# A hybrid decoder layer on eight cores: loads laid out by partition, and one load of x held back for the output weights

## The chip, the cores and the metric

The kernel runs on the 8 cores of one Trainium2 chip. Each core computes one of the 8 sequences of the batch and exchanges nothing with the others. The metric is the device time of the slowest core in microseconds (us), as a median over runs: 670.33 us before the change (3 runs, 669.57 to 670.59).

## What is computed

One decoder layer on x of shape (8, 2048, 1024). All head groups read one input projection; the sum goes through one output projection and a layer norm:

```
proj = x @ w_in                                # 1024 -> 5120
x_m, z_m, q_a, k_a, v_a, z_a, q_c, z_c = split(proj, 1024, 1024, 512 x 6)
x_conv = silu(causal_conv(x_m))                # 4 taps
out_m  = (norm(mlstm(x_conv, x_m)) * g + skip * x_conv) * silu(z_m)   # 4 heads of 256
out_a  = moba(rotary(q_a), rotary(k_a), v_a) * silu(z_a)  # blocks of 256, own + top 3 past
out_c  = softmax(q_c @ k_mem / sqrt(128)) @ v_mem * silu(z_c)         # 256 memory tokens
x      = LayerNorm(2**0.25 * x + [out_m | out_a | out_c] @ w_out)
```

k_mem and v_mem are the halves of mem @ w_mem_kv. Inputs and output are float32; the kernel multiplies in bf16 and accumulates in float32.

## The kernel before

**Tiles.** The 2048 tokens of a core are four tiles of 512. The transposed x (xT, features on the partitions) comes in by tiles of 1 MB as bf16 into two buffers `X[0]`, `X[1]`. The weights of the input projection come in by groups of 512 columns, 1 MB each as bf16, into three buffers `WR`. The output weights (`WO`, 4 MB) are first cast once in HBM (`wob_s`, 8 pieces, event "castwo") and later loaded plain in four parts of 1 MB (event "ldwo", signals `d_wo[0]` to `d_wo[3]`).

**Passes.** Each tile of x is read twice. In the first pass (n = 0 to 3 in `load_x`) it is projected to xm, zm, k and v, and the mLSTM chunks run along with it. In the second (n = 4 to 7) it is projected to q, qc, za and zc for the two attentions. n = 6 is the third tile in the second pass. After each pair of tiles the weight buffers are filled with the next group. The memory keys and values (km, vm) lie between the passes. Output projection (event "O", line 881) and layer norm of a tile run beside the attention of the next.

**Order.** `make_plan()` writes one list of events by hand and by weaving lists according to estimated durations. Each engine walks this list and takes its own events, so the instruction order on every engine is fixed at build time; semaphores only delay it. Two engines issue transfers. GpSimd (POOL in the profile), whose queue is q0, issues all loads that cast from float32 to bf16: xT, w_in, w_kv, memT and the casts of w_out. It also does rotations (L1491), copies of the mLSTM state (L1497) and gating (L1504). SyncE (SP), whose queue is q1, issues the plain ones: rows of x, small constants, positions, `trig_s` (rotary tables parked in HBM), `catm_s` (mLSTM outputs parked in HBM), the four parts of `WO`, and the output y. A wait in front of a load holds everything behind it on that engine.

**Lines.** L1451 issues every load of GpSimd; L1456 to L1476 hold the waits for a free buffer. TensorE's projections are L670, L672, L674 (vm) and L676, the convolution L687, the scores L798 to L811, the weighted values L834 and the output projection L881. VectorE evacuates q and k with the rotary factors at L1146 to L1148. L1647 loads a part of `WO`; part 3 waits until the last tile of `catm_s` has been stored. All inputs lie in HBM as the host hands them over, row by row: the 8 rows of 512 that one partition takes of a group are 8 runs of 2 KB, 128 rows apart.

Of the kernel before, what the change touches and what calls it, by code (L numbers as in the profile page):

```python
# [7 lines left out]
BF16 = mybir.dt.bfloat16  # L8
# [5 lines left out]
P = 128  # L14
NT = 2048
DM = 1024
INW = 5120
# [335 lines left out]
def build_nc(counts):  # L353
    nc = bass.Bass("TRN2", target_bir_lowering=False)

    def din(name, shape, dt=F32):
        return nc.dram_tensor(name, list(shape), dt, kind="ExternalInput").ap()

    xT_d = din("xT", [DM, NT])
    x_d = din("x", [NT, DM])  # L360
    memT_d = din("memT", [DM, 256])
    pos_d = din("pos", [1, NT], I32)
    w_in_d = din("w_in", [DM, INW])
    w_kv_d = din("w_kv", [DM, 1024])
    w_out_d = din("w_out", [2048, DM])
    convw_d = din("convw", [P, 8, 4])
    convb_d = din("convb", [P, 8])
    bd_d = din("w_bd", [P, 5, 32])
# [7 lines left out]
    y_d = nc.dram_tensor("y", [NT, DM], F32, kind="ExternalOutput").ap()  # L376
    catm_d = nc.dram_tensor("catm_s", [4, P, 8, 512], BF16, kind="Internal").ap()
    trig_d = nc.dram_tensor("trig_s", [4, P, 1024], F32, kind="Internal").ap()
    wob_d = nc.dram_tensor("wob_s", [P, 16, 1024], BF16, kind="Internal").ap()

    w_in_v = w_in_d.rearrange("(kc p) n -> p kc n", p=P)
    w_kv_v = w_kv_d.rearrange("(kc p) n -> p kc n", p=P)
    w_out_v = w_out_d.rearrange("(kc p) n -> p kc n", p=P)
    xT_v = xT_d.rearrange("(kc p) t -> p kc t", p=P)
    memT_v = memT_d.rearrange("(kc p) t -> p kc t", p=P)

    PLAN, WL, SLOT, ITEMS, HEADS = make_plan()
    W_COL = {"xm": 0, "zm": 1024, "q": 2048, "k": 2560, "v": 3072, "za": 3584, "qc": 4096, "zc": 4608}

    with ExitStack() as es:  # L390
        ARENA_BYTES = 206 * 1024 - 4544
# [88 lines left out]
        MEMT = view(84224, [P, 8, 256])  # L480
# [157 lines left out]
        with nc.Block() as block:  # L638
# [808 lines left out]
            def _(pool):  # L1447
                w = Waits(pool)

                def load(s, label, dst, src):  # L1450
                    pool.dma_start(out=dst, in_=src).then_inc(*s.inc(*label))  # L1451

# [3 lines left out]
                def load_weights(g):  # L1456
                    kind, part, j = WL[g]
                    if g >= 3:
                        k0, p0, j0 = WL[max(k for k in range(g) if SLOT[k] == SLOT[g])]
                        w.wait_ge(*bank.is_full((k0, 1 if k0 == "vm" else 4 * p0 + 3, j0 if k0 in ("km", "vm") else 2 * j0 + 1)))  # L1460
                    if (kind, j) == ("zc", 1):
                        w.wait_ge(*bank.is_free(("o", 15, 1)))
                    if kind in ("km", "vm"):
                        src = w_kv_v[:, :, 0:512] if kind == "km" else w_kv_v[:, :, 512:1024]
                    else:
                        src = w_in_v[:, :, W_COL[kind] + 512 * part:W_COL[kind] + 512 * part + 512]
                    load(d_w[SLOT[g]], (g,), WR[SLOT[g]][:], src)

                def load_x(n):
                    if n >= 2:  # L1470
                        if n < 6:
                            w.wait_ge(*bank.is_full(("v", 3, n - 2)))
                        else:
                            w.wait_ge(*bank.is_full(("za", 3, n - 6)))
                            w.wait_ge(*bank.is_full(("zc", 3, n - 6)))
                    load(d_x[n % 2], (n,), X[n % 2][:], xT_v[:, :, 512 * (n % 4):512 * (n % 4) + 512])  # L1476

                def rotate(kind, c, j):
                    key = (kind, c, j)
# [24 lines left out]
                        pool.tensor_tensor(CATM[j % 2][:, c, :], TG[:, ec, :], CATM[j % 2][:, c, :], ALU.mult).then_inc(*outm.inc(j, h, ec))  # L1504

                def load_first(g, k):
                    load(d_w0[g][k], ("w",), WR[g][:, 4 * k:4 * k + 4, :], w_in_v[:, 4 * k:4 * k + 4, 512 * g:512 * g + 512])

                load(d_x0[0], ("x",), X[0][:, 0:4, :], xT_v[:, 0:4, 0:512])
                load_first(0, 0)  # L1510
                pool.memset(BDM, 1.0).then_inc(*consts.inc("one", "bdm"))
                w.wait_ge(*consts["one", "bdm"])
# [1 line left out]
                pool.affine_select(out=blocks, in_=blocks, pattern=[[-4, 32], [0, 4]], compare_op=ALU.is_ge, fill=0.0, base=0, channel_multiplier=1).then_inc(*consts.inc("bdm0"))  # L1514
                w.wait_ge(*consts["bdm0"])
                pool.affine_select(out=blocks, in_=blocks, pattern=[[4, 32], [0, 4]], compare_op=ALU.is_ge, fill=0.0, base=3, channel_multiplier=-1).then_inc(*consts.inc("bdm"))
                load(d_x0[1], ("x",), X[0][:, 4:8, :], xT_v[:, 4:8, 0:512])
                load_first(0, 1)
                pool.memset(ident[:], 1.0).then_inc(*consts.inc("one", "ident"))
                w.wait_ge(*consts["one", "ident"])  # L1520
# [25 lines left out]
                for ev in PLAN:  # L1546
                    kind, a = ev[0], ev[1:]
                    if kind == "ldw":
                        load_weights(*a)
                    elif kind == "ldx":  # L1550
                        load_x(*a)
                    elif kind == "pj" and a[3] == 3 and a[0] in ("q", "k"):
                        rotate(*a[0:3])
                    elif kind == "cb":
                        m_copy(*a)
                    elif kind == "tr":
                        gated_out(*a)
                    elif kind == "kmb":
                        w.wait_ge(*bank.is_full(("vm", 1, 0)))
                        w.wait_ge(*bank.is_full(("tr", 3, 3)))  # L1560
                        w.wait_ge(*outm[3, 3, 1])
                        pool.memset(SELT[0], 0.0).then_inc(*pads.inc("selt0"))
                        pool.memset(SELT[1], 0.0).then_inc(*pads.inc("selt"))
                    elif kind == "ldm":
                        w.wait_ge(*bank.is_full(("U", 11, 3)))
                        w.wait_ge(*halo[3])
                        load(d_mem, ("mem",), MEMT[:], memT_v)
                        pool.memset(VM[:, :, :, 128:130], 2.0).then_inc(*pads.inc("vm"))
                    elif kind == "castwo":
                        load(d_wos[a[0] // 4], a, wob_d[:, 2 * a[0]:2 * a[0] + 2, :], w_out_v[:, 2 * a[0]:2 * a[0] + 2, :])  # L1570

            @block.sync
            def _(sp):
# [59 lines left out]
                for ev in PLAN:  # L1633
                    kind, a = ev[0], ev[1:]
                    if kind == "ldwo":
# [8 lines left out]
                            w.wait_ge(*hnv[3])  # L1644
                        else:
                            w.wait_ge(*d_cats[3])
                        sp.dma_start(out=WO[:, k0:k0 + 4, :], in_=wob_d[:, k0:k0 + 4, :]).then_inc(*d_wo[part].inc("w"))  # L1647
                    elif kind == "pos0":
                        w.wait_ge(*d_x[1][1])
                        load_pos(0)  # L1650
# [32 lines left out]
    return build_nc(counts)  # L1683


def _prep_shared(inp):
    f = np.float32
    sh = {}
    sh["w_in"] = np.ascontiguousarray(inp["w_in"], dtype=f)
    sh["w_kv"] = np.ascontiguousarray(inp["w_mem_kv"], dtype=f)  # L1690
    sh["w_out"] = np.ascontiguousarray(inp["w_out"], dtype=f)
    sh["convw"] = np.ascontiguousarray(np.asarray(inp["mlstm_conv_w"], dtype=f).T.reshape(8, P, 4).transpose(1, 0, 2))
    sh["convb"] = np.ascontiguousarray(np.asarray(inp["mlstm_conv_b"], dtype=f).reshape(8, P).T)

# [19 lines left out]
def _in_maps(inp, cores):  # L1714
    sh = _prep_shared(inp)
    x = np.asarray(inp["x"], dtype=np.float32)
    mem = np.asarray(inp["mem"], dtype=np.float32)
    pos = np.asarray(inp["positions"], dtype=np.int32)
    maps = []
    for b in cores:  # L1720
        m = dict(sh)
        m["x"] = np.ascontiguousarray(x[b])
        m["xT"] = np.ascontiguousarray(x[b].T)
        m["memT"] = np.ascontiguousarray(mem[b].T)
        m["pos"] = np.ascontiguousarray(pos[b].reshape(1, NT))
        maps.append(m)
    return maps
# [7 lines left out]
```

## Time and profile before

| What | Value |
|---|---|
| median of 3 runs | 670.33 us |
| profiled execution | 669.63 us |
| its span (slowest core, 6) | 668.1 us |
| spans of the 8 cores | 662.0 to 668.1 us |
| TensorE busy | 620.4 us, 93% |
| VectorE busy | 419.2 us, 63% |
| ScalarE busy | 349.7 us, 52% |
| GpSimd busy | 162.0 us, 24% |
| q0, GpSimd's transfers | 34464 packets, 36.18 MB, 41.5% of 16 engines |
| q1, SyncE's transfers | 9792 packets, 36.16 MB, 16.2% |

The profile is one execution, so its rows are set against 669.63 us. Sizes in MB are what lands; a load that casts reads twice as much. Shares of a DMA queue are the time that its packets took, over 16 engines; packets overlap a little, so shares above 1 occur. "PEclk" is the granted TensorE clock: 1.00 is 2.4 GHz, 0.50 is 1.2 GHz. "Landing" is the time from issue to the last byte.

### The profile page before, as it was taken

The page shows a single profiled execution, that of the slowest core. Times are in us where ns is not written, and L with a number is a line of the kernel's source. Part 1 is how long each engine was busy: PE and PEld are TensorE (multiplying, and loading weights), DVE is VectorE, ACT ScalarE, POOL GpSimd, SP SyncE. Part 2 cuts the span into 40 slices and gives each one's busy share as a digit, 9 for nine tenths or more (in the row PEclk, how much of TensorE's full clock was granted, in tenths as well). Part 3 has the DMA queues.
Part 4 walks back from the last instruction along what each step waited for, and adds up shares of the span by engine and source line. Part 5 has one row for each costly group of instructions (what it writes and reads, how often), then busy time and mean ns, then how long its engine had stood idle before and what let it go on. Part 6 is the DMA issues. An engine that isn't in the chain of part 4 may idle for free.

```text
span 668.1 us, 14026 instructions; the slowest of 8 cores (662.0 to 668.1 us)
## 1 busy us (share of the span) xinstructions
PE 620.4 (93%) x4336; PEld 347.9 (52%) x4416; DVE 419.2 (63%) x972; ACT 349.7 (52%) x670; POOL 162.0 (24%) x201
## 2 busy tenths in 40 slices
PE   3999999899899999997897998999999999999995
PEld 2455556455555565653443554554455555555542
DVE  5216557897668667986467668867443647343576
ACT  0466448375769775632256754441666455566400
POOL 8002123474125323773127110024000000000000
PEclk9999999999999999997899999999999999999998
DMA  9955639369987477689934999325401223111322
GB/s 111 169 83 66 109 36 139 40 76 177 120 139 102 127 94 98 85 140 186 187 43 112 268 231 179 124 92 95 64 1 64 98 94 127 65 64 65 127 95 95
DMA packets 44328, 73.25 MB, mean 110 GB/s; under 512 B 2528, under 2 KB 34400, under 8 KB 42720
## 3 DMA queue, kind: packets, MB, share of 16 engines
q0 software_dynamic: 34464, 36.18, 41.5%
q1 hardware_dynamic: 9792, 36.16, 16.2%
q8 instruction: 39, 0.64, 0.4%
q14 instruction: 33, 0.27, 0.1%
HBM read 93.83 MB, written 18.87 MB: 169 GB/s over the span
## 4 chain that ended last, share of the span: by engine, by line
PE 76%; DVE 6%; DMA 6%; issue 5%; ACT 4%; POOL 1%; DVEq 0%; ACTq 0%; POOLq 0%
PE ps L676 25%; PE ps L881 15%; PE ps L670 8%; PE ps L834 5%; DMA arena<-xT 4%; PE ps L687 4%; PE ps L798 4%; PE ps L800 3%; DMA arena<-w_in 2%; PE ps L764 2%; PE ps L752 1%; DVE arena L1326 1%; PE ps L846 1%; PE ps L730 1%; PE ps L742 1%
## 5 line engine op out<-in xcount | busy, mean ns | idle before, releaser
L676 PE MATMUL ps<-arena 128*128 128x512 bf16 x863 | 228.5, 384 | 7.8 <-DMA arena<-w_in 3.2
L1051 ACT ACTIVATE arena<-ps 128x512 bf16<-128x512 f32 (+1 forms) x176 | 100.9, 578 | 90.1 <-PE ps L800 36.5
L881 PE MATMUL ps<-arena 128*128 128x512 bf16 x493 | 122.3, 379 | 0.9 <-issue 0.2
L676 PEld LDWEIGHTS ps<-arena 128*128 128x128 bf16 x896 | 82.6, 99 | 63.3 <-issue 10.7
L670 PE MATMUL ps<-arena 128*128 128x512 bf16 x368 | 99.9, 379 | 4.9 <-DMA arena<-w_in 2.9
L881 PEld LDWEIGHTS ps<-arena 128*128 128x128 bf16 x512 | 47.9, 98 | 47.0 <-issue 0.2
L1491 POOL TENSOR_TENSOR arena<-arena 128x512 bf16<-128x512 f32 x32 | 40.6, 1267 | 125.3 <-DVE arena L1148 125.2
L834 PEld LDWEIGHTS ps<-arena 128*128 128x128 bf16 x672 | 51.0, 98 | 34.5 <-issue 1.8
L1249 DVE SCALAR_TENSOR_TENSOR arena<-arena,ps 128x257 f32<-128x257 f32 x120 | 52.5, 480 | 24.4 <-PE ps L752 23.7
L834 PE MATMUL ps<-arena 128*128 128x129 bf16 x672 | 66.6, 220 | 0.9 <-ACT arena L1051 0.8
L1497 POOL CAST arena<-arena 128x514 bf16<-128x514 f32 x60 | 37.3, 624 | 80.5 <-PE ps L764 72.1
L1007 ACT CAST arena<-ps 128x512 bf16<-128x512 f32 x64 | 37.0, 588 | 32.4 <-PE ps L730 23.3
L1355 DVE SCALAR_TENSOR_TENSOR arena<-arena,ps 128x512 f32<-128x512 f32 x32 | 21.9, 685 | 48.4 <-PE ps L881 47.6
L961 ACT CAST arena<-ps 128x512 bf16<-128x512 f32 (+1 forms) x60 | 34.5, 579 | 30.7 <-PE ps L676 24.1
L670 PEld LDWEIGHTS ps<-arena 128*128 128x128 bf16 x384 | 33.9, 97 | 28.9 <-issue 4.6
L798 PE MATMUL ps<-arena 128*128 128x512 bf16 (+1 forms) x121 | 45.0, 372 | 2.7 <-DVE arena L1326 2.7
L1168 DVE SCALAR_TENSOR_TENSOR arena<-arena,ps 128x512 bf16<-128x512 f32 x32 | 21.8, 687 | 37.1 <-ACT arena L940 37.1
L1023 ACT COPY arena<-ps 128x257 f32<-128x257 f32 x64 | 23.8, 371 | 38.4 <-PE ps L764 33.2
L1504 POOL TENSOR_TENSOR arena<-arena 128x512 bf16<-128x512 f32 x32 | 37.1, 1180 | 18.7 <-DVE arena L1297 18.6
L1451 POOL DMA_DIRECT2D arena<-w_in x22 | 19.4, 880 | 79.3 <-PE ps L676 51.7
L1326 DVE SCALAR_TENSOR_TENSOR arena<-ps,arena 128x128 bf16<-128x128 f32 x128 | 36.0, 344 | 1.2
L1239 DVE SCALAR_TENSOR_TENSOR arena<-ps,arena,triT 128x128 bf16<-128x128 f32 x64 | 22.2, 347 | 20.2 <-PE ps L742 20.0
(153 smaller groups left out, 927.3 us busy)
## 6 DMA issues: line engine op xcount, KB each, us to landing
arena<-w_in POOLq DMA_DIRECT2D x18, 1024.0 KB, 13.0
arena<-x SPq DMA_DIRECT2D x16, 512.0 KB, 4.0
arena<-xT POOLq DMA_DIRECT2D x7, 1024.0 KB, 24.9
y<-arena SPq DMA_DIRECT2D x14, 512.0 KB, 2.7
wob_s<-w_out POOLq DMA_DIRECT2D x8, 512.0 KB, 10.4
catm_s<-arena SPq DMA_DIRECT2D x4, 1024.0 KB, 12.3
arena<-wob_s SPq DMA_DIRECT2D x4, 1024.0 KB, 11.4
arena<-catm_s SPq DMA_DIRECT2D x4, 1024.0 KB, 7.1
```

Source lines behind the costliest of these rows:

```text
L670: mm = pe.matmul(ps[b][:], X[j % 2][:, kc, sl128[c]], WR[sl][:, kc, :], start=kc == 0, stop=kc == 7)
L676: mm = pe.matmul(ps[b][:], WR[sl][:, kc, cs], X[xslot(kind, j)[1]][:, kc, :], start=kc == 0, stop=kc == 7)
L798: mm = pe.matmul(ps[b][:, lo:512], KA[:, h, sl128[kc]], qa[:, h, lo:512], start=True, stop=not (selw or own))
L834: mm = pe.matmul(ps[b][:, o:o + 129], E[:, idx % 4, lo + k * P:lo + (k + 1) * P], v, start=quarter % 2 == 0 and (idx, kc) == first, stop=q ...
L881: mm = pe.matmul(ps[b][:], src, WO[:, kc, half * 512:(half + 1) * 512], start=kc == 0, stop=kc == 11)
L1007: act.copy(dst, src).then_inc(*bank.freed(("U", i, u)))
L1051: act.activation(out=E[:, idx % 4, lo:hi], in_=ps[BANK["s", idx]][:, lo:hi], func=AF.Exp, scale=SC128).then_inc(*bank.freed(("s", idx)))
L1249: dve.scalar_tensor_tensor(C32[:, h, dc, 0:257], C32[:, h, dc, 0:257], WX[i // 4 % 2][:, 48 + n:49 + n], ps[BANK["D", i, h, dc]][:, 0:257] ...
L1326: stt = dve.scalar_tensor_tensor(ON[:, g % 2, sl128[quarter]], views[b][:, quarter % 2, 0:128], RD[:, g % 2, quarter:quarter + 1], Z[T][:, ...
L1491: pool.tensor_tensor(dst, RT1, RT2, ALU.add).then_inc(*rot.inc(*key))
L1497: pool.tensor_copy(CBF[:, h, :, 0:257], C32[:, h, :, 0:257]).then_inc(*cbf.inc(i, h))
L1504: pool.tensor_tensor(CATM[j % 2][:, c, :], TG[:, ec, :], CATM[j % 2][:, c, :], ALU.mult).then_inc(*outm.inc(j, h, ec))
```

## The change

The host hands xT, memT, w_in, w_kv and w_out over in another layout: what one partition takes of a load lies together. A 1 MB load has one run of 16 KB per partition in HBM (8 KB in bf16 on chip) where it had eight of 2 KB. The first loads take half of such a run. memT has one run of 8 KB, a piece of w_out 8 KB (4 KB in `wob_s`) instead of two rows of 4 KB. Bytes, the number of transfers and the engines that issue them stay. The loads of `WO` name the same addresses in a flat form. Second, `load_x(6)` waits for `d_wo[3]`.

```diff
-    xT_d = din("xT", [DM, NT])
+    xT_d = din("xT", [4, P, 8 * 512])
-    memT_d = din("memT", [DM, 256])
+    memT_d = din("memT", [P, 8 * 256])
-    w_in_d = din("w_in", [DM, INW])
-    w_kv_d = din("w_kv", [DM, 1024])
-    w_out_d = din("w_out", [2048, DM])
+    w_in_d = din("w_in", [INW // 512, P, 8 * 512])
+    w_kv_d = din("w_kv", [2, P, 8 * 512])
+    w_out_d = din("w_out", [P, 16 * DM])
...
+                def flat(t):
+                    return t.rearrange("p a b -> p (a b)")
...
                     if kind in ("km", "vm"):
-                        src = w_kv_v[:, :, 0:512] if kind == "km" else w_kv_v[:, :, 512:1024]
+                        src = w_kv_d[0 if kind == "km" else 1]
                     else:
-                        src = w_in_v[:, :, W_COL[kind] + 512 * part:W_COL[kind] + 512 * part + 512]
-                    load(d_w[SLOT[g]], (g,), WR[SLOT[g]][:], src)
+                        src = w_in_d[W_GROUP[kind] + part]
+                    load(d_w[SLOT[g]], (g,), flat(WR[SLOT[g]]), src)
...
                             w.wait_ge(*bank.is_full(("zc", 3, n - 6)))
-                    load(d_x[n % 2], (n,), X[n % 2][:], xT_v[:, :, 512 * (n % 4):512 * (n % 4) + 512])
+                        if n == 6:
+                            w.wait_ge(*d_wo[3]["w"])
+                    load(d_x[n % 2], (n,), flat(X[n % 2]), xT_d[n % 4])
...
-                    load(d_w0[g][k], ("w",), WR[g][:, 4 * k:4 * k + 4, :], w_in_v[:, 4 * k:4 * k + 4, 512 * g:512 * g + 512])
+                    load(d_w0[g][k], ("w",), flat(WR[g])[:, 2048 * k:2048 * k + 2048], w_in_d[g][:, 2048 * k:2048 * k + 2048])
-                load(d_x0[0], ("x",), X[0][:, 0:4, :], xT_v[:, 0:4, 0:512])
+                load(d_x0[0], ("x",), flat(X[0])[:, 0:2048], xT_d[0][:, 0:2048])
...
-                        load(d_wos[a[0] // 4], a, wob_d[:, 2 * a[0]:2 * a[0] + 2, :], w_out_v[:, 2 * a[0]:2 * a[0] + 2, :])
+                        load(d_wos[a[0] // 4], a, wob_d[:, 2048 * a[0]:2048 * a[0] + 2048], w_out_d[:, 2048 * a[0]:2048 * a[0] + 2048])
...
+def _grouped(a, n):
+    a = np.asarray(a, dtype=np.float32)
+    kc = a.shape[0] // P
+    a = a.reshape(kc, P, a.shape[1] // n, n).transpose(2, 1, 0, 3)
+    return np.ascontiguousarray(a.reshape(a.shape[0], P, kc * n))
```

## Rows read from the trace of the kernel before

**Rows 1.** Cores: span, mean granted TensorE clock.

```profile
core 0: 662.8 us, clock 0.990
...
core 4: 667.3 us, clock 0.984
...
core 6: 668.1 us, clock 0.990
```

**Rows 2.** The page, core 6: parts 1, 3 and 6.

```profile
PE 620.4 (93%) x4336; PEld 347.9 (52%) x4416; DVE 419.2 (63%) x972; ACT 349.7 (52%) x670; POOL 162.0 (24%) x201
...
q0 software_dynamic: 34464, 36.18, 41.5%
...
arena<-wob_s SPq DMA_DIRECT2D x4, 1024.0 KB, 11.4
```

**Rows 3.** Chain that ended last, in order of time: start us, us, what.

```profile
2.50 11.60 DMA arena<-w_in
14.34 9.77 PE ps L676 x33
...
296.25 29.51 DMA arena<-xT
...
330.23 2.59 PE ps L676 x12
```

**Rows 4.** Waits of PE, core 6: us in total, times, longest us.

```profile
PE ps L674 <- DMA arena<-w_kv: 4.4, 1, 4.4
...
PE ps L670 <- DMA arena<-w_in: 2.9, 2, 2.7
PE ps L676 <- DMA arena<-xT: 2.8, 1, 2.8
```

**Rows 5.** Windows, core 6: busy us (count) by engine, PEclk, DMA share, GB/s.

```profile
327.00:329.00 2.00, 2.00 (x7) 0.82 (x6) 1.04 (x2) 0.00 (x0) 0.00 (x0) 0.50 1.17 173
329.00:331.00 2.00, 2.00 (x10) 1.06 (x9) 1.20 (x2) 0.62 (x2) 0.00 (x0) 0.75 1.20 167
```

**Rows 6.** DMA view, 290 to 326: queues (packets, MB, share), issues (KB, us to landing).

```profile
q0 software_dynamic: 3444, 3.48, 74.7%
q1 hardware_dynamic: 576, 3.15, 28.3%
...
arena<-w_kv POOLq DMA_DIRECT2D x1, 1024.0 KB, 16.4
...
catm_s<-arena SPq DMA_DIRECT2D x1, 1024.0 KB, 12.5
```

**Rows 7.** Line 1451, GpSimd's issues: duration ns min/median/max.

```profile
L1451 POOL DMA_DIRECT2D arena<-w_in x22: 747/896/948, 2.5 to 466.8; - x22
...
L1451 POOL DMA_DIRECT2D wob_s<-w_out x8: 679/718/750, 140.4 to 320.9; - x8
```

**Rows 8.** DMA queue q0, 466.8 to 478.8 (a lone load).

```profile
q0 software_dynamic: 1040, 1.05, 58.1%
```

**Rows 9.** DMA queue q0, 140.4 to 148.4 (a cast of w_out).

```profile
q0 software_dynamic: 295, 0.55, 58.4%
```

**Rows 10.** DMA traffic, 290.3 to 310.3, by slices of 0.5 us.

```profile
GB/s 0 0 115 213 418 305 98 152 172 102 84 203 139 41 115 154 125 131 199 281 371 354 350 352 229 213 141 176 148 160 221 180 170 121 100 125 61 92 119 131
```

**Rows 11.** Timeline of GpSimd, core 6: start us, us, instruction, [idle before].

```profile
290.34 0.94 POOL L1451 DMA_DIRECT2D arena<-w_kv  x1
...
437.81 1.26 POOL L1491 TENSOR_TENSOR arena<-arena 128x512 bf16<-128x512 f32 x1 [44.29 <-DVE arena L1148]
```

**Rows 12.** DMA issue on core 0 at 289.9: KB, us to landing.

```profile
arena<-w_kv POOLq DMA_DIRECT2D x1, 1024.0 KB, 10.4
```

**Rows 13.** Timeline of PE, core 6.

```profile
307.03 1.86 PE L674 MATMUL ps<-arena 128*128 128x512 bf16 x4 [4.35 <-DMA arena<-w_kv]
```

**Rows 14.** Timeline of PE, core 0.

```profile
305.66 0.59 PE L674 MATMUL ps<-arena 128*128 128x512 bf16 x2 [1.08 <-DVE arena L1148]
...
322.80 0.59 PE L676 MATMUL ps<-arena 128*128 128x512 bf16 x2 [2.73 <-DMA arena<-xT]
```

**Rows 15.** Timeline of SyncE, core 6.

```profile
381.29 0.32 SPq L1647 DMA_DIRECT2D arena<-wob_s  x1
```

More of the change, by code:

```diff
@@ L378, in build_nc @@
     trig_d = nc.dram_tensor("trig_s", [4, P, 1024], F32, kind="Internal").ap()
[L379 to L385, printed above, removed]
+    wob_d = nc.dram_tensor("wob_s", [P, 16 * 1024], BF16, kind="Internal").ap()
     PLAN, WL, SLOT, ITEMS, HEADS = make_plan()
-    W_COL = {"xm": 0, "zm": 1024, "q": 2048, "k": 2560, "v": 3072, "za": 3584, "qc": 4096, "zc": 4608}
+    W_GROUP = {"xm": 0, "zm": 2, "q": 4, "k": 5, "v": 6, "za": 7, "qc": 8, "zc": 9}
     with ExitStack() as es:
@@ L1516, in _ @@
                 pool.affine_select(out=blocks, in_=blocks, pattern=[[4, 32], [0, 4]], compare_op=ALU.is_ge, fill=0.0, base=3, channel_multiplier=-1).then_inc(*consts.inc("bdm"))
-                load(d_x0[1], ("x",), X[0][:, 4:8, :], xT_v[:, 4:8, 0:512])
+                load(d_x0[1], ("x",), flat(X[0])[:, 2048:4096], xT_d[0][:, 2048:4096])
                 load_first(0, 1)
@@ L1566, in _ @@
                         w.wait_ge(*halo[3])
-                        load(d_mem, ("mem",), MEMT[:], memT_v)
+                        load(d_mem, ("mem",), flat(MEMT), memT_d)
                         pool.memset(VM[:, :, :, 128:130], 2.0).then_inc(*pads.inc("vm"))
                     elif kind == "castwo":
-                        load(d_wos[a[0] // 4], a, wob_d[:, 2 * a[0]:2 * a[0] + 2, :], w_out_v[:, 2 * a[0]:2 * a[0] + 2, :])
+                        load(d_wos[a[0] // 4], a, wob_d[:, 2048 * a[0]:2048 * a[0] + 2048], w_out_d[:, 2048 * a[0]:2048 * a[0] + 2048])
             @block.sync
@@ L1646, in _ @@
                             w.wait_ge(*d_cats[3])
-                        sp.dma_start(out=WO[:, k0:k0 + 4, :], in_=wob_d[:, k0:k0 + 4, :]).then_inc(*d_wo[part].inc("w"))
+                        sp.dma_start(out=WO[:, k0:k0 + 4, :].rearrange("p a b -> p (a b)"), in_=wob_d[:, 1024 * k0:1024 * k0 + 4096]).then_inc(*d_wo[part].inc("w"))
                     elif kind == "pos0":
@@ L1688, in _prep_shared @@
     sh = {}
-    sh["w_in"] = np.ascontiguousarray(inp["w_in"], dtype=f)
-    sh["w_kv"] = np.ascontiguousarray(inp["w_mem_kv"], dtype=f)
-    sh["w_out"] = np.ascontiguousarray(inp["w_out"], dtype=f)
+    sh["w_in"] = _grouped(inp["w_in"], 512)
+    sh["w_kv"] = _grouped(inp["w_mem_kv"], 512)
+    sh["w_out"] = _grouped(inp["w_out"], 1024)[0]
     sh["convw"] = np.ascontiguousarray(np.asarray(inp["mlstm_conv_w"], dtype=f).T.reshape(8, P, 4).transpose(1, 0, 2))
@@ L1722, in _in_maps @@
         m["x"] = np.ascontiguousarray(x[b])
-        m["xT"] = np.ascontiguousarray(x[b].T)
-        m["memT"] = np.ascontiguousarray(mem[b].T)
+        m["xT"] = _grouped(x[b].T, 512)
+        m["memT"] = _grouped(mem[b].T, 256)[0]
         m["pos"] = np.ascontiguousarray(pos[b].reshape(1, NT))
```

## The prediction

> **What bounds the kernel now.** I read the cores first. The eight spans run from 662.0 to 668.1 us and fall in two groups, one like core 0 at 662.8, one like cores 4 and 6 at 667.3 and 668.1 [rows 1]. The time is that of the slowest. The page gives TensorE (PE) 620.4 us of 668.1, 93% [rows 2]. It is the bound, and a gain can only come from its idle time and from stretches at a lower clock. The chain that ended last is almost all PE, with two long DMA pieces: 11.60 us of w_in at the start and 29.51 us of xT from 296.25 [rows 3]. The waits of PE say the same in another way: w_kv 4.4, w_in 2.9, xT 2.8 us [rows 4]. Each was a load from GpSimd's queue q0. The windows show what follows the last: the granted clock is 0.50 from 327 to 329 and 0.75 to 331, the 1.2 GHz level instead of 2.4 for 3 of 4 us, after PE had stood still [rows 5]. That costs 1.0 + 0.5 = 1.5 us.
>
> So I look at q0. From 290 to 326 it moved 3444 packets in 74.7% of 16 engines' time: 0.747 x 36 x 16 / 3444 = 0.125 us per packet, one run of 512 elements, 2 KB read and 1 KB written. A 1 MB load has 64 of them on each engine, so 8.0 us. The queue of SyncE (q1) took 0.283 x 36 x 16 / 576 = 0.283 us for a packet of 3.15 MB / 576 = 5.5 KB, so 51.7 ns per KB with nothing cast [rows 6].
>
> **Part by part: the layout.** 27 loads of 1 MB, 6 of the first halves and memT have 1024 or 512 runs each; afterwards each has 128, one per partition. The 8 casts of w_out go from 256 to 128. q0 has 34464 packets, which is 27 x 1024 + 6 x 512 + 1024 + 8 x 256 + 42 x 16 exactly, the last term one per engine and transfer [rows 2]; it would have 42 x (128 + 16) = 6048. No engine instruction is added or taken away. GpSimd's issue takes 0.896 us for a load of mostly 1024 runs and 0.718 for 256 [rows 7]; that slope makes 0.2 us less per load. It waits on PE in its queue anyhow, so this counts only as 0.2 us earlier landing.
>
> What does a byte cost after it? From below: a cast packet reads 2 bytes for each byte that lands, and long plain packets cost 51.7 ns per KB, so 103 ns per KB landed and 6.6 us per MB. From above in the sense of no gain: 8.0 us. A load that ran alone at 466.8 has 0.581 x 12 x 16 / 1040 = 0.107 us per packet, 6.9 us per MB, with 1 KB packets [rows 8], so the packet's size is at best a part of the 8.0. The cast of w_out, whose packets are twice as long, took 0.584 x 8 x 16 / 295 = 0.253 us, no better per byte [rows 9]. It writes to HBM, though, which the loads don't. A worse cost can't be excluded either: no cast packet of 8 KB is in this trace, and the doubled one is 1% dearer per byte than 0.125. I take 6.6, since the nearest row in packet length, q1's, is that, and keep 8.0 as one end and 9 to 10 as the other.
>
> Second, who gets the engines. At 299 to 303 the traffic rises to 350 GB/s [rows 10] while catm's spill, landed 12.5 us after its issue, is in flight, and w_kv, issued at 290.34 [rows 11], lands 16.4 us after issue [rows 6]. On core 0 it took 10.4 [rows 12]. A spill with 8 KB packets beside 1 KB packets gets most of the engines' time. With 8 KB landing per packet on both sides the cast load gets a half of the turns, and as it reads 16 KB in each, more than half of the time. The Trainium skill, "DMA: Bandwidth & Descriptors", section "Queues, rings and completion order", says that each engine goes round its queues packet by packet; by that the share shifts to q0 as just said, and the trace (350 GB/s in the middle of a load whose own rate is near 150) agrees.
>
> *w_kv.* PE goes on at 307.03 after 4.35 us, so it wants it at 302.7 [rows 13]. With core 0's 10.4 us it would land at 300.7, with the shorter transfer at 299. The 4.4 us go. But what is late next is seen on core 0: PE there waits 1.08 us for VectorE's L1148 in the middle of these matmuls, and wants xT at 322.80 - 2.73 = 320.1 [rows 14]; with 0.4 us allowed for core 6's later place, 320.5. That is the new want time of xT.
>
> *xT.* It landed at 296.25 + 29.51 = 325.8. Three loads lie in the queue up to it: 3 x (8.0 - 6.6) = 4.2 us earlier. Of the last 1 MB part of the output weights, issued in this stretch and landing beside xT (the page's median for such a part is 11.4 us [rows 2]), I put half behind xT by the new share: 32 KB x 51.7 ns per engine = 1.7 us. Issue 0.2. So 319.7, just ahead of 320.5: PE goes on at 320.5 instead of 326.0 (0.2 after the landing), 5.5 us. The clock loss of 1.5 us after that stall goes with it. The bounds: no faster bytes, only the turns, 323.9, a stall of 3.4 us and the clock loss kept on some cores; all faster, 5.5 + 1.5 plus some half a microsecond of issue.
>
> *Start.* PE's first projection waits until 14.34 for two half loads in a row [rows 3]. 1 MB x 1.4 = 1.4 us, less what the small loads of SyncE hold: 1.2. Ends 0 and 2.5. The chain has 33 matmuls in 9.77 us there, 0.30 us each against 2.59 / 12 = 0.216 later in the same chain [rows 3]; that slow opening comes whenever PE begins, so it shifts and stays.
>
> *w_in later* (2.9 us in two waits [rows 4]): 1.4 + 0.2 and the better share against a trig load beside it give about 2.5, with ends 0 and 2.9.
>
> **The added wait.** The x tile n = 6 waits for d_wo[3], which SyncE issues at 381.29 [rows 15] and which needs some 11.4 us [rows 2]: GpSimd stands until 392.7 at the latest. Behind it in its queue are two w_in loads, xT's next tile and then nothing until the rotation at 437.81, before which it idles 44.29 us [rows 11]. That rotation follows the first projection that reads the late tile, which at its pace between attention work begins some 5 us before, near 433 (an estimate). Three loads at 8.0 us from 392.7, with 2 us to start, end at 418.7: cover 14 us, cost 0. If the queue were so slow that this cover went, each us beyond it would be one of PE. In return the output weights and catm's tiles come in without a cast load beside them and land earlier. PE has no wait for either among its waits today, so 0 again, bounds 1 us gained and 0.5 lost. The casts of w_out land long before their use, 0.
>
> **The sum.** Core 6: 1.2 + 5.5 + 1.5 + 2.5 = 10.7, so 668.1 - 10.7 = 657.4. Core 4 [rows 1], taken without the last term since I count on that wait only where I see it: 667.3 - 8.2 = 659.1. Core 0 loses the start and its 2.73 us wait for xT [rows 14]: 662.8 - 3.9 = 658.9. The slowest is at 659.1. The profiled execution took 669.63 for a span of 668.1, 1.5 outside it, so 660.6. It lay 0.7 under the median of the three runs, 670.33, which I add back: 661.3.
>
> **Rivals.** *B, the turns alone.* Bytes cost 8.0 as before. w_kv comes in time, xT at 323.9, start unchanged. PE gains 326.0 - 323.9 = 2.1 us at xT, 1.5 at the clock if the shorter wait leaves it alone, 0.2 in issue: 3.8, so 666.5. For it: the lone load's 6.9 us with short packets, and the w_out casts. The Trainium skill speaks for it too: "DMA: Bandwidth & Descriptors", "Specifications", sets full rate from 512 B a piece upwards, and the runs of 2 KB are above that already. By this rule alone the layout gives nothing per byte; the lone load agrees in part. Against it: q0's packets in crowded stretches cost 17% more than alone.
>
> *C, nothing happens.* The runs are cut into small packets again by whoever makes the descriptors, so neither bytes nor turns change, and the wait is covered: 670.3. Against it: SyncE's 1 MB transfers, with rows equally long, go as 8 KB packets (5.5 KB is the mean over them and shorter ones [rows 6]), so long rows stay whole there.
>
> *D, slower: long cast packets cost more per byte.* One engine then reads 16 KB and writes one partition's 8 KB in a row, with less overlap. At 10 us per MB the two opening half loads, 1 MB, are 2 us later, xT lands at 325.8 + 6.0 - 1.9 = 329.9, 3.9 later than the resumption at 326.0 even after the turns, and the later w_in 1 us later: 2 + 3.9 + 1 = 6.9, so 677.2. It decides from about 8.6 us per MB, where xT's three loads eat up what the turns gave. Against it: q1's long packets show no such loss.
>
> *E, further:* the start at its good end, 1.3 us more, w_in's 2.5 us on every core and PE's wait of 1.08 us for VectorE [rows 14] too: 661.3 - 1.3 - 2.5 - 1.1 = 656.4. For it: this stretch's crowd is thinned as a whole. Against it: PE's other waits are not for transfers.
>
> **Numbers.** Forecast 0.46 (658 to 664), B 0.26 (664 to 668.5), C 0.08, D 0.09, E 0.11. About 0.2%, 1.3 us, is what a measurement can tell from no change. B's upper edge is still faster than that. Faster 0.83, same 0.08, slower 0.09. The range leaves out D, C and the tails of B and E: 656 to 668.
>
> **What would show it.** q0 with 6048 packets (C: 34464). Its share divided by packets: 0.83 us for 8 KB if 6.6 us per MB, 1.0 in B, over 1.07 in D. No w_kv wait of PE. A wait for xT under 1 us, in B about 3. First projection near 13.1. No half clock after 320. The wait for d_wo[3] in GpSimd's queue, with no wait of PE between 390 and 440. Wrong would be: a w_kv wait that stays, a new wait of PE for a SyncE load (trig, pos, wob_s) that gave up its turns, or VectorE's chain at 302 to 312 growing into what the load no longer hides.

## The result, and the profile after

The changed kernel takes 668.16 us in the median of 19 runs, the kernel before, run beside it, 670.19 us. The ratio is 0.997 with a 95% interval of 0.9956 to 0.9983: faster, by 0.3% where I had forecast 1.3%. The time lies just outside the range of 656 to 668. Medians are over all executions, while ratios leave out those in which some cores ran long at a lower granted clock.

The profiled execution took 669.01 us. Its cores (span, mean granted clock) stand against [rows 1]:

```profile
core 4: 657.1 us, clock 0.991
core 5: 667.5 us, clock 0.986
core 6: 664.8 us, clock 0.988
```

Core 4 is 10.2 us shorter than core 4 of before, more than the 8.2 that I had summed for it, but that is no hit: in another execution of the same kernel core 4 took 666.6. Core 5 is where core 6 had been, and the slowest core is the time. The page (core 5), parts 1, 3:

```profile
PE 626.4 (94%) x4416; PEld 348.4 (52%) x4416; DVE 419.1 (63%) x972; ACT 350.3 (52%) x670; POOL 151.1 (23%) x201
...
q0 software_dynamic: 6048, 36.18, 33.7%
q1 hardware_dynamic: 9792, 36.16, 16.4%
```

6048 packets in place of 34464 [rows 2], to the packet what the layout was to do. Next the DMA view from 290 to 326 on core 5 (queues: packets, MB, share; issues: KB, us to landing), against [rows 6]:

```profile
q0 software_dynamic: 517, 3.84, 67.9%
q1 hardware_dynamic: 514, 2.77, 23.8%
...
arena<-w_kv POOLq DMA_DIRECT2D x1, 1024.0 KB, 13.4
...
catm_s<-arena SPq DMA_DIRECT2D x1, 1024.0 KB, 14.2
arena<-xT POOLq DMA_DIRECT2D x1, 1024.0 KB, 22.5
arena<-wob_s SPq DMA_DIRECT2D x1, 1024.0 KB, 18.0
```

The x load lands 22.5 us after its issue at 296.42, at 318.9. Before it was 29.5 [rows 3]. A queue's share times 36 us is its time on 16 engines: q0 took 0.747 x 36 / 3.48 = 7.7 us per MB before [rows 6] and takes 0.679 x 36 / 3.84 = 6.4 now. An MB of these rows is a million bytes; a load of 1024 KB has 1.05 of them, so that is 8.1 and 6.7 us per load. In the same rows SyncE's transfers have become slower: catm's spill 14.2 instead of 12.5.

The waits of PE on core 5 (us in total, times, longest) against [rows 4]:

```profile
PE ps L792 <- DVE arena L1349: 4.2, 1, 4.2
PE ps L670 <- DMA arena<-w_in: 4.1, 2, 2.8
...
PE ps L754 <- DVE arena L1142: 1.3, 1, 1.3
...
PE ps L668 <- DVE arena L1142: 1.1, 1, 1.1
```

The waits for w_kv, for xT and for the later w_in are gone. What is left for w_in is at the start. New are 4.2 us behind VectorE's L1349, which adds the rows of x to the output projection, and waits for the rotary factors (L1142), the two longest of them shown. Where in time the gain is made and lost is best read from SyncE's queue, whose instructions are the same in all kernels here. First core 6 of before, then core 5 of after (start us, duration, instruction), the loads of `trig_s` and of the stores of y the first and the third; for core 5 also the row load behind the first store:

```profile
290.52 0.32 SPq L1591 DMA_DIRECT2D arena<-trig_s  x1
...
310.03 0.32 SPq L1591 DMA_DIRECT2D arena<-trig_s  x1
...
344.20 0.32 SPq L1591 DMA_DIRECT2D arena<-trig_s  x1
...
408.37 0.34 SPq L1621 DMA_DIRECT2D y<-arena  x1
...
428.88 0.35 SPq L1621 DMA_DIRECT2D y<-arena  x1
```

```profile
291.04 0.32 SPq L1590 DMA_DIRECT2D arena<-trig_s  x1
...
312.82 0.32 SPq L1590 DMA_DIRECT2D arena<-trig_s  x1
...
339.20 0.32 SPq L1590 DMA_DIRECT2D arena<-trig_s  x1
...
401.61 0.34 SPq L1620 DMA_DIRECT2D y<-arena  x1
412.75 0.33 SPq L1576 DMA_DIRECT2D arena<-x  x1
...
427.98 0.35 SPq L1620 DMA_DIRECT2D y<-arena  x1
```

Core 5 starts 0.5 us behind and is 2.8 behind at the second load of `trig_s`. By the third it is 5.0 ahead, at the first store 6.8 ahead. By the third store it is only 0.9 ahead, and it ends 0.6 ahead. So the gain that I had argued for at 300 to 340 was made, 7.8 us of it, and it was given back at two places: 2.3 us at 291 to 313 and 5.9 us between the first and the third store.

**The second loss.** The row load at 412.75 goes into the buffer that the first store reads, so it waits until that store has landed. GpSimd's, SyncE's and VectorE's rows there:

```profile
380.79 0.59 POOL L1448 DMA_DIRECT2D arena<-xT  x1 [19.82 <-DMA arena<-wob_s]
381.38 0.54 POOL L1448 DMA_DIRECT2D arena<-w_in  x1
384.71 0.53 POOL L1448 DMA_DIRECT2D arena<-w_in  x1 [2.80 <-PE ps L664]
385.23 0.54 POOL L1448 DMA_DIRECT2D arena<-xT  x1
```

```profile
y<-arena SPq DMA_DIRECT2D x1, 512.0 KB, 11.1
```

```profile
417.12 0.69 DVE L1349 SCALAR_TENSOR_TENSOR arena<-arena,ps 128x512 f32<-128x512 f32 x1 [5.22 <-DMA arena<-x]
```

GpSimd stands at `d_wo[3]` for 19.82 us and then issues four cast loads, 4 MB, within 5 us. The store lands 11.1 us after issue. Before, the same store took 7.1 us; on core 4 of after, 5.5. Then the row load is late, VectorE idles 5.22 us, PE 4.2, and the windows (busy us and count by engine, clock, DMA share, GB/s) show what follows a pause:

```profile
400.00:410.00 10.00, 9.35 (x67) 5.03 (x66) 8.42 (x17) 5.00 (x11) 0.00 (x0) 1.00 0.97 207
410.00:420.00 10.00, 5.78 (x30) 2.63 (x29) 4.39 (x10) 1.82 (x4) 0.00 (x0) 0.82 0.44 126
```

PE is busy 5.78 of 10 us at a clock of 0.82.

The eight cores of this execution bear this out. The later the bunch is let go, the nearer it stands to the store and the longer the store takes. On cores 0, 2, 4 and 7 the first held load goes out 23.9 to 25.6 us before the store, the store takes 5.5 to 8.0 us, and the spans are 657.1 to 659.2. On cores 1, 3, 5 and 6 it goes out 20.8 to 22.1 us before, the store takes 8.6 to 11.1 us, and the spans are 661.2 to 667.5.

**The first loss.** VectorE on core 5 waits for the rotary factors:

```profile
298.14 0.69 DVE L1140 TENSOR_TENSOR arena<-ps,arena 128x512 f32<-128x512 f32 x1 [3.75 <-DMA arena<-trig_s]
```

```profile
arena<-trig_s SPq DMA_DIRECT2D x1, 512.0 KB, 6.9
```

The load of `trig_s` took 6.9 us where core 6 of before had 3.4. It is issued at 291.04, 0.2 us behind w_kv. The same four cores are apart here already: `trig_s` lands in 6.8 to 7.0 us on cores 1, 3, 5 and 6, in 4.4 to 5.1 on the others.

### The profile page after: what moved, and what is told of

It is laid out like the page before. It is cut to its first block, busy times and chain, and to the rows that moved or that the text cites. A ratio compares the mean times of both kernels' runs of the same rounds, so it can differ in the third digit from the quotient of the medians.

```text
span 667.5 us, 14107 instructions; the slowest of 8 cores (657.1 to 667.5 us)
## 1 busy us (share of the span) xinstructions
PE 626.4 (94%) x4416; PEld 348.4 (52%) x4416; DVE 419.1 (63%) x972; ACT 350.3 (52%) x670; POOL 151.1 (23%) x201
## 3 DMA queue, kind: packets, MB, share of 16 engines
q0 software_dynamic: 6048, 36.18, 33.7%
## 4 chain that ended last, share of the span: by engine, by line
PE 75%; DVE 8%; DMA 8%; issue 4%; ACT 3%; POOL 1%; DVEq 0%; ACTq 0%; SPq 0%; POOLq 0%
PE ps L670 24%; PE ps L875 15%; PE ps L664 8%; PE ps L828 5%; PE ps L792 4%; PE ps L681 3%; PE ps L794 2%; DMA arena<-w_in 2%; DMA arena<-wg 2%; PE ps L746 2%; PE ps L758 2%; DMA y<-arena 2%; DVE arena L1141 1%; DMA arena<-trig_s 1%; DVE arena L1142 1%
## 5 line engine op out<-in xcount | busy, mean ns | idle before, releaser
L670 PE MATMUL ps<-arena 128*128 128x512 bf16 x896 | 233.8, 383 | 4.1 <-DMA arena<-w_in 4.1
L875 PE MATMUL ps<-arena 128*128 128x512 bf16 x512 | 127.1, 383 | 0.0
L664 PE MATMUL ps<-arena 128*128 128x512 bf16 x384 | 102.9, 379 | 1.0 <-DVE arena L1233 1.0
L1349 DVE SCALAR_TENSOR_TENSOR arena<-arena,ps 128x512 f32<-128x512 f32 x32 | 21.9, 685 | 54.9 <-PE ps L875 49.6
L792 PE MATMUL ps<-arena 128*128 128x512 bf16 (+1 forms) x128 | 48.1, 376 | 6.9 <-DVE arena L1349 4.2
L1017 ACT COPY arena<-ps 128x257 f32<-128x257 f32 x64 | 23.9, 373 | 29.3 <-PE ps L758 18.7
L1140 DVE TENSOR_TENSOR arena<-ps,arena 128x512 f32<-128x512 f32 x32 | 22.1, 689 | 21.4 <-PE ps L670 13.8
L1037 ACT ACTIVATE arena<-arena 128x256 bf16<-128x256 f32 x60 | 31.1, 593 | 5.6 <-DVE arena L1275 3.8
## 6 DMA issues: line engine op xcount, KB each, us to landing
arena<-xT POOLq DMA_DIRECT2D x7, 1024.0 KB, 22.5
```

Of the source, the lines that this page charges most:

```text
L664: mm = pe.matmul(ps[b][:], X[j % 2][:, kc, sl128[c]], WR[sl][:, kc, :], start=kc == 0, stop=kc == 7)
L670: mm = pe.matmul(ps[b][:], WR[sl][:, kc, cs], X[xslot(kind, j)[1]][:, kc, :], start=kc == 0, stop=kc == 7)
L792: mm = pe.matmul(ps[b][:, lo:512], KA[:, h, sl128[kc]], qa[:, h, lo:512], start=True, stop=not (selw or own))
L875: mm = pe.matmul(ps[b][:], src, WO[:, kc, half * 512:(half + 1) * 512], start=kc == 0, stop=kc == 11)
```

## The experiments

Each ran beside the kernel before, and its ratio is to that. After the first result my theory was that the layout alone is good for 1% and that the bunch of cast loads behind the added wait takes it back.

**One: the layout alone, and the wait alone.**

```diff
# e1_layout_only, from the changed kernel
-                        if n == 6:
-                            w.wait_ge(*d_wo[3]["w"])
# e2_wait_only, from the kernel before
+                        if n == 6:
+                            w.wait_ge(*d_wo[3]["w"])
```

> The new layout without the wait for the output weights. Theory T1: the loss of the changed kernel at 401 to 417 us comes from the wait, which bunches four cast loads (4 MB) at 381 to 386 us right ahead of the first store of y; without it the first of them goes at about 361, the queue is shorter by 402, the first store of y takes 7 us or less instead of 11.1 and PE keeps the lead of 7 us: ratio 0.987 to 0.992 (662 to 665 us). Rival T2: the long cast packets alone starve the store: store near 11 us, ratio 0.997 as with the wait. Rival T3: the loss is scatter of the clock on single cores: ratio 0.997 with no wait for rows of x.

> The old layout with the wait added. T1 in its form that needs both, bunch and long packets: short packets leave the store its turns, ratio 0.998 to 1.003. If the bunch alone is enough: the first store of y takes 10 us or more, PE waits 3 to 5 us for VectorE at the first rows, ratio 1.004 to 1.010. T2 and T3: 1.000.

The layout alone: 679.2 us, ratio 1.0106 [1.0085, 1.0126], slower than before. The wait alone: 671.62, 1.0002 [0.9986, 1.0017], nothing. My theory fell. With long pieces everywhere, it is the wait that makes the layout worth anything. What the layout alone costs is in these rows of its slowest core, 0 (675.3 us): PE's largest wait, SyncE's timeline, the landing of the spill.

```profile
PE ps L875 <- DMA arena<-wob_s: 8.9, 1, 8.9
```

```profile
361.70 1.08 SPq L1592 DMA_DIRECT2D catm_s<-arena  x1
...
389.38 0.32 SPq L1644 DMA_DIRECT2D arena<-wob_s  x1
```

```profile
catm_s<-arena SPq DMA_DIRECT2D x1, 1024.0 KB, 27.6
```

The last part of `WO` may be issued only once catm is parked. With cast loads of long packets beside it that spill takes 27.6 us; on core 6 of before it took 17.1 at the same place. The part goes out at 389.38 and PE stands 8.93 us for it. On its fastest core, 1 (656.1 us), the spill took 16.1 and there is no such wait. Over its eight cores that spill took 16.1 to 28.2 us, over those of before 12.3 to 18.3. The added wait keeps the cast load of tile 6 out of that stretch. I had costed it as 0, with at most 1 us gained; between e1 and the changed kernel lie 1.4%, some 9 us.

**Two: the last x tile behind the second row load, and the changed kernel once more.**

```diff
                         if n == 6:
                             w.wait_ge(*d_wo[3]["w"])
+                        if n == 7:                                  # e3_x7_late
+                            w.wait_ge(*d_xr[row_slot(2)][2])
```

> The changed kernel, and the load of the fourth tile of x in the second pass also waits until row tile 2 of x has landed; one of the four bunched loads is taken out of the store's way. T1 and T2: the store of y beside it gets shorter (from 11.1 to about 7 us), the wait of VectorE for a row of x goes, ratio 0.986 to 0.990 (661 to 664 us). The moved load is not needed before 450 us. T3: no change from the changed kernel, 0.997.

> The changed kernel as it is, beside the other three on the same chip: ratio 0.995 to 0.998. All theories say so; it shows on which cores the first store of y is late and whether their spans are the long ones (T1, T2) or not (T3).

667.73 us, 0.9942 [0.9923, 0.9961], beside 668.99, 0.9958 [0.9942, 0.9974] for the unchanged copy: no difference that can be told. The first store was repaired (2.6 to 3.4 us), but the load released then ran into the second: on the slowest core, 4 (666.6 us), it is issued at 415.80, the row load that waits for it only at 424.26, and PE waits 1.8 us. The damage moved by one store. The copy also says that the late store isn't the only way to a long span. Its slowest core, 6 (666.9 us), has it, with 9.6 us; but on core 4 (666.0 us) the first store took 6.0 us, and the core was late before it, with the store issued at 407.08.

**Three: place or length.** Is it that a packet is long, or that its bytes lie together in HBM? `e5_short_near` keeps the pieces as short as before and lays them nearly side by side, `e6_mid_runs` makes them half as long as the change does. Neither has the wait.

```diff
-    w_in_d = din("w_in", [INW // 512, P, 8 * 512])
+    w_in_d = din("w_in", [INW // 512, P, 8, 520])      # e5: 512 of 520 read
+    w_in_d = din("w_in", [INW // 512, P, 4, 1032])     # e6: 1024 of 1032 read
```

> What it does: each load's pieces keep the length they had before (1 to 2 KB read at a time for most loads), but the host lays them nearly side by side in HBM, with a gap of a few elements so that they aren't joined. No added wait. It tells the length of a packet from its place in HBM. Theory of turns (a long packet holds an engine for longer than a plain one, so GpSimd's queue gets a larger share): nothing changes, ratio to the kernel before 0.998 to 1.002, the x load issued at 296.4 lands near 323, the cosine load at 290 lands 3.4 us after its issue, PE has no wait for the last part of the output weights. Theory of place (neighbouring addresses in HBM are read faster): the x load lands near 319, ratio 0.990 to 1.010 as in the runs of the new layout.

> What it does: pieces of half the length between the two layouts (4 KB read at a time), no added wait. A step between the kernel before (spill of catm lands 17.1 us after its issue, ratio 1) and the new layout alone (27.6 us, 1.0106). Theory of turns: all lies between, the spill at 20 to 25 us, the x load of 296 landed at 319 to 323, ratio 0.997 to 1.008. If only the cost of making descriptors counted: all of the gain and loss is there or gone at this length already, so landings equal to one of the two ends.

e5: 671.89 us, 1.0012 [0.9997, 1.0027]. e6: 674.42, 1.0047 [1.0024, 1.007]. The DMA view of e5's slowest core (4) for the same stretch:

```profile
q0 software_dynamic: 3235, 3.26, 68.0%
...
arena<-xT POOLq DMA_DIRECT2D x1, 1024.0 KB, 30.0
```

That is 0.680 x 36 / 3.26 = 7.5 us per MB, 7.7 before, and the x load takes 30.0 us. So place does nothing that can be seen, length does it. A lone load near 467 us says it without a crowd: before 0.581 x 12 / 1.05 = 6.6 us per MB [rows 8], which is the 6.9 us per load of the prediction, and (q0 in 12 us from the issue, first e5, core 4, then after, core 5)

```profile
q0 software_dynamic: 1040, 1.05, 57.0%
```

```profile
q0 software_dynamic: 144, 1.05, 47.4%
```

6.5 and 5.4 us per MB; e1, which differs from e5 in the pieces alone, has 5.4 too. In e6 the byte price is already that of the long pieces (0.638 x 36 / 3.58 = 6.4), while the landings are mostly those of the short ones: `trig_s` beside w_kv 3.2 to 5.0 us over the cores, the spill 12.8 to 20.2, the x load 29.4 on core 0, where PE still waits 4.2 for w_kv and 2.8 for xT. Half the length brings none of the gain at 300 to 340 on its slow cores. That e6 is slower than before has a part that lies earlier: its cores issue the first load of `trig_s` at 292.0 in the median, 290.6 before, and the slowest, core 0, at 296.36, after 7.0 us of waits for w_in at the start. Why, no run here shows.

**Four: short pieces where SyncE is on the path; the last x tile after the stores.** `e7_mixed` has long pieces except for tiles 6 and 7 of x and the groups q, qc, za, zc of the second half, and no wait. `e8_x7_row4` is the changed kernel with a second wait.

```diff
+                    if n >= 6:                                      # e7_mixed
+                        load(d_x[n % 2], (n,), X[n % 2][:], xTs_d[n - 6][:, :, 0:512])
...
+                        if n == 7:                                  # e8_x7_row4
+                            w.wait_ge(*d_xr[row_slot(4)][4])
```

> What it does: the new layout everywhere except for the last two tiles of x of the second half and the four weight groups q, qc, za, zc of the second half, whose pieces stay short; no added wait. Those are the casts that run at 337 to 390, beside the spill of catm and the last part of the output weights. Theory of turns: the gain of 290 to 340 stays (x landed near 319, no wait of PE there), the spill lands about 17 us and the last part of the output weights about 12 us after issue, PE has no wait for it, ratio 0.985 to 0.993. Rival (the loss at 390 comes from transfers being earlier, not longer): the wait of 8.9 us for the last part stays on some cores and the ratio is 1.00 to 1.01.

> What it does: the changed kernel, and its last x tile waits further until the x rows of output tile 4 have landed (about 431). The casts of that tile then stand beside none of the first three stores of y. Theory (the span of the slow cores is set by the first stores and row loads at 401 to 420, which run beside the bunch of casts): no wait of VectorE for x rows over 2 us, no wait of PE at the scores behind it, ratio 0.986 to 0.993. Rival (the slow cores are set by the cosine load at 290, 7 to 8 us in place of 3 to 4): the waits at 401 to 420 go and the ratio stays 0.993 to 0.997. A second rival (the late x tile is itself missed by PE near 440): PE gets a wait for x there, ratio over 1.

e7: 665.98 us, 0.9912 [0.9891, 0.9933]. No core waits for `WO`, the spill takes 18.5 us on core 3 and 12.5 on core 0. So it was the length of the packets beside it, and not the earlier loads, that cost 9 us in e1. e8: 664.54 us, 0.990 [0.988, 0.992], the fastest kernel of this study, by the ratios 0.6% under the copy of the changed one. SyncE and GpSimd on its slowest core, 5 (661.6 us):

```profile
402.56 0.34 SPq L1622 DMA_DIRECT2D y<-arena  x1
...
422.45 0.35 SPq L1622 DMA_DIRECT2D y<-arena  x1
```

```profile
431.04 0.53 POOL L1448 DMA_DIRECT2D arena<-xT  x1 [44.84 <-DMA arena<-x]
```

It comes to the first store 0.95 us later than core 5 of after and is 5.5 ahead at the third. 19.89 us lie between the two stores, where after has 26.37 and before 20.51. That settles the second loss: three cast loads instead of four leave the first store alone (4.1 us). The last one lands in 9.1 us, with no wait of PE for it.

**Five: do the two repairs add, and is the layout needed?**

> What it does: long pieces everywhere except the last two x tiles and the four weight groups q, qc, za, zc of the second half; only the last x tile waits (for the x rows of output tile 4), the one before it goes at its old place. It joins the two edits that helped by themselves (short pieces beside the spill: 0.9912; last x tile after the first stores: 0.990). If both act on the same loss (the first store and rows at 401 to 420, and the last part of the output weights): ratio 0.986 to 0.992, no better than the better of the two. If they act on different losses: 0.980 to 0.986. If the short pieces only made the transfers longer: 0.992 to 0.997.

> What it does: the kernel before with its old layout, and the two waits of the best run so far (third x tile after the output weights, fourth x tile after the x rows of output tile 4). It tells whether the gain of 0.990 needs the layout. If layout and order each do their part (casts landed 5 us earlier at 296 to 320 by the layout, first stores undisturbed by the order): ratio 0.995 to 1.000 here, waits of PE for w_kv and x at 305 to 323 as in the kernel before. If the order alone made it: ratio 0.988 to 0.993.

```diff
# e9_row4_mixed, from e7_mixed
+                        if n == 7:
+                            w.wait_ge(*d_xr[row_slot(4)][4])
# e10_row4_old, from the kernel before
+                        if n == 6:
+                            w.wait_ge(*d_wo[3]["w"])
+                        if n == 7:
+                            w.wait_ge(*d_xr[row_slot(4)][4])
```

e9: 665.16 us, 0.9926 [0.9896, 0.9955], no better than either. The repairs don't add, as if they mended the same loss, though the intervals would hide 0.2%. e10: 670.28, 0.9998 [0.9982, 1.0013]. Both waits in the old layout bring nothing, though the stores on its slowest core are as even as in e8 (408.96, 419.32, 428.85), since that core has lost its time before: w_kv 4.6 and xT 2.6 us of PE's waits. The gain needs the long packets at 290 to 340, and then either an order that keeps long packets off SyncE's spill and stores (e8) or short ones there (e7).

**Six: the two smaller terms, each on top of e8.**

```diff
+                    if kind == "vm":                                # e11_row4_vshort
+                        load(d_w[SLOT[g]], (g,), WR[SLOT[g]][:], w_kvs_d[:, :, 0:512])
...
+                    load(d_w0[g][k], ("w",), WR[g][:, 4 * k:4 * k + 4, :], w0s_d[g][:, 4 * k:4 * k + 4, 0:512])   # e12_row4_start
...
+                load(d_x0[0], ("x",), X[0][:, 0:4, :], x0s_d[0][:, 0:4, 0:512])
```

> What it does: long pieces and both waits, but one single load, the second half of w_kv issued at 290, keeps short pieces. It tells what the cosine and sine load beside it costs. Theory of turns: that load of trig_s lands 3.4 to 4.5 us after its issue in place of 4.7 to 8.1, VectorE's wait for it goes from 4 to 8 us on the slow cores to 1 to 5, and w_kv lands later by 1 to 3 us, so PE can get its old wait for w_kv back on the slow cores: ratio 0.986 to 0.994. If the load of trig_s is late for another cause (later issue only): it stays at 5 to 7 us and the ratio at 0.990.

> What it does: long pieces and both waits, but the loads of the start (first two x tiles, first three groups of input weights) keep short pieces. It measures the start term by itself. My forecast of 1.2 us gained at the start would show as a loss of 1.2 us here: ratio 0.992. What the changed kernel's trace shows (first projection earlier, second half of it later, vector engine waits 8.7 us for the gate weights in place of 2.9) would give 0.988 to 0.990: PE's last wait for w_in of the start ends at the same time within 0.3 us, the gate weights land 5 us earlier.

e11: 665.15 us, 0.9923 [0.9899, 0.9948]. With one short load beside it, `trig_s` lands in 4.6 us on core 1 (3.2 to 5.3 over the cores, 4.7 to 7.1 in e8), and PE's old wait is back:

```profile
PE ps L669 <- DMA arena<-w_kvs: 4.4, 1, 4.4
```

```profile
292.81 0.32 SPq L1596 DMA_DIRECT2D arena<-trig_s  x1
...
312.35 0.32 SPq L1596 DMA_DIRECT2D arena<-trig_s  x1
...
341.55 0.32 SPq L1596 DMA_DIRECT2D arena<-trig_s  x1
```

From the first to the second load of `trig_s` 19.54 us, as before the change (19.51), and 21.87 on e8's core 5; from the first to the third 48.7, where e8 has 47.5. So the long w_kv is worth about 1.2 us net between these two slowest cores: it takes away PE's wait of 4.4 and costs VectorE's for the factors. In the time of the kernel that isn't resolved.

In e12 the first two x tiles and the first three weight groups are short again: 665.39 us, 0.9918 [0.9894, 0.9942]. The point lies where my 1.2 us would put it, but the intervals of e8 and e12 overlap, so the time alone doesn't decide. The first load of `trig_s` marks how far each core has come at 290: the medians over eight cores are 290.6 before and 290.6 after, 290.4 in e8 and 291.0 in e12. Against before the changed kernel has gained nothing there; e8 against e12 would give 0.6 us. The cores of one execution lie 1.5 to 3.0 us apart at this mark, so the start is worth between 0 and some 0.6 us by it, and no run settles it.

## Why the forecast missed

*Bytes.* I took 6.6 us for a 1 MB load in long packets. Measured in the crowd: 0.679 x 36 x 16 / 517 = 0.756 us for a mean packet of 7.43 KB, which makes 6.7 us per load. The 6.6 had mixed two units: 51.7 ns is the time of 1000 bytes, and for 1024 KB the same row gives 6.8. Rivals B and D, whose bytes cost as much as before or more, fell by this, though the time came out nearer to B's 666.5 than to my forecast, in B's range and by another mechanism than B's. The Trainium skill's rule that full rate is reached from 512 B a piece ("DMA: Bandwidth & Descriptors", "Specifications") is not how these cast loads behave: e5 and e1 differ only in the piece, 2 against 16 KB read, and the lone load costs 6.5 and 5.4 us per MB.

*w_kv and xT.* xT landed at 318.9, forecast 319.7, and PE's waits of 4.4 and 2.8 us went. The clock from 327 to 331 is 1.00 throughout, so the 1.5 us went with them. The sum had left out that the wait for w_kv is followed by such a stretch too, in before on core 6 and, after the waits for VectorE, in after on core 5:

```profile
308.00:310.00 2.00, 2.00 (x8) 0.90 (x6) 1.94 (x4) 0.32 (x1) 0.00 (x0) 0.50 1.04 100
310.00:312.00 2.00, 2.00 (x6) 0.71 (x5) 0.85 (x3) 0.64 (x2) 1.82 (x2) 0.50 1.03 137
```

```profile
310.00:312.00 2.00, 1.80 (x9) 1.04 (x10) 1.66 (x3) 0.00 (x0) 0.69 (x2) 0.62 0.99 156
312.00:314.00 2.00, 2.00 (x11) 0.90 (x9) 1.85 (x6) 0.66 (x2) 1.10 (x1) 0.53 1.01 160
```

With 0.76 from 312 to 314 that cost some 2.5 us before and 1.6 after (estimates from the clock of each window), so about 1 us was gained that no term holds. w_kv landed at 304.3 instead of 299, 13.4 us after issue. It cost nothing only because PE came later too: VectorE had become the bound there, which I had seen on core 0 [rows 14] but not sized. With its own wait for `trig_s`, core 5 lost 2.3 us to it that no term of the sum holds.

*Later w_in.* The 2.9 us on the slow core are gone.

*Start*, mis-sized: 1.2 forecast, 0 seen at the mark of 290 against before. PE's rows on core 5 say why:

```profile
13.26 5.30 PE L670 MATMUL ps<-arena 128*128 128x512 bf16 x16 [2.78 <-DMA arena<-w_in]
19.91 6.42 PE L670 MATMUL ps<-arena 128*128 128x512 bf16 x29 [1.34 <-DMA arena<-w_in]
```

It goes on 1.1 us earlier than at 14.34 [rows 3], runs dry, and resumes at 19.91; core 6 of before ran through, and core 0 of before resumed at 19.85. Only the first half load had come earlier. The gate weights of SyncE landed later meanwhile (VectorE waits 8.7 us for them, 2.9 before), which here hit nobody.

*The lead.* Core 5's 6.8 us at the first store are close to what the sum for core 4 gives without the start, 8.2 - 1.2 = 7.0. That closeness is partly luck. For core 6, beside which core 5 is set here, the sum without the start is 10.7 - 1.2 = 9.5, and from the mark of 290 on 0.5 + 6.8 = 7.3 us are gained: 2.2 short, about the 2.3 lost at 291 to 313.

*The added wait, and what q1 loses*, the step that failed. The sum gave the whole gain of 9.0 us to the layout; by itself the layout costs 1.06% (e1). I costed the wait at "cover 14 us, cost 0" by asking when PE wants the held loads, and that is so: x was in time. The sign "no wait of PE between 390 and 440" failed: PE stood 4.2 us there, behind VectorE's wait for a row of x. What I left out is that the four casts, let go together, stand beside SyncE's first store. I had put the shift of turns down as a gain for q0 and priced what q1 loses only for catm and the last part of `WO`, each at nothing, because PE did not wait for them before. The slack there was small. VectorE wants the next row 417.12 - 5.22 - 401.61 = 10.3 us after the first store's issue. With 7.1 us for the store and some 4 for the row load it was missed by under 1 us before (VectorE waited 0.8 us there); with 11.1 and 4.2 it is missed by 5. That costs 5.9 us on core 5, and about 0.6% between the changed kernel and e8. The list of what would be wrong named a SyncE load that gives up its turns, `trig_s` and `WO`; both came (`trig_s` in after, `WO` in e1), but with no price in the sum and almost no chance behind them.

From the forecast's 9.0 us gain 2.0 were left against the kernels of that day. The order after 400 holds some 4 us of the difference (e8 is 664.54, a copy of after 668.99, both against a kernel before within 0.7 us of each other); the start is at most 1.2; the rest, near 2 us, I put down to the wait for `trig_s` at 291 to 313 and to which of eight cores is unlucky, by subtraction and not by a run. That last part stays open: cores with the same instructions and no exchange differ in their spans by 10.4 us in one execution of after. The four cores of after with `trig_s` landing in 6.8 us or more are the four longest, and I found nothing in the rows that says beforehand which cores these will be.

## What to carry to other kernels

In these runs longer pieces of a cast load made its bytes cheaper and gave its queue a larger share of each engine, and the second was paid by the other queue: before pricing the gain, list that queue's transfers in the stretch with their slack, stores included, since a store sets free the buffer of the next load. A wait that holds loads back lets them go in a bunch later, so ask what stands beside the bunch, and hold one of them back further. Where the slowest of many cores is the time, compare a landmark in the instruction stream over the cores rather than the sum of waits.

## What the runs showed of the hardware

The length of a cast piece, not its place in HBM, sets both price and share: 6.6 us per million bytes landed alone with 2 KB read per packet, 6.5 with the same pieces laid nearly side by side, 5.4 with 16 KB. At 4 KB read the crowd's price was already 6.4 against 7.5 to 7.7, yet the whole kernel was 0.5% slower than before, in part by a loss ahead of 290 us whose cause stays open.

At equal bytes a long cast load holds a plain transfer up for longer: 512 KB of `trig_s` beside w_kv landed in 3.2 to 5.7 us with short pieces (before) and in 4.4 to 7.0 with long ones (after), the last spill of catm in 12.3 to 18.3 us (before) and 16.1 to 28.2 (e1). The Trainium skill tells the mechanism ("DMA: Bandwidth & Descriptors", "Queues, rings and completion order"): an engine takes a whole packet from one queue before it turns to the next. The runs agree in direction; how long a packet may hold an engine no run here measured by itself.

GpSimd's issue became shorter by more than the slope of [rows 7] gave: a w_in load takes 0.566 us in the median with 128 pieces, where it had 0.896 with 1024, so 0.33 us less instead of the 0.2 that I had counted.
